# Two-by-two block products of a feed-forward stage: block results combined in TensorE's banks instead of on VectorE, with the products reordered

### What does this kernel compute?

```python
D_MODEL = 1024
BATCH = 1
SEQ = 256
D_FF = 2816

def swiglu(x, w_in, w_out):
    gu = x @ w_in
    g, u = jnp.split(gu, 2, axis=-1)
    return (jax.nn.silu(g) * u) @ w_out

def first_block(...):
    for l in range(DEPTH):
        x = x + 0.5 * swiglu(rms_norm(x, ffn1_norm[l]), ffn1_w_in[l], ffn1_w_out[l])
        x = x + mixer(...)
        x = x + 0.5 * swiglu(rms_norm(x, ffn2_norm[l]), ffn2_w_in[l], ffn2_w_out[l])
    return rms_norm(x, final_norm)
```

### What was edited?

The first product of a group is copied by ScalarE (`seed`) from b_x into b_y, and later products accumulate on both copies, so that three of the four results are complete in a bank, or are once one subtraction is done. ScalarE makes two more copies per group (`second_product`, `hold`), VectorE has two subtractions left of six combinations. Members 1 and 2 of a group change places in time, so do some down units, the loads, and the instruction lists of ScalarE and VectorE, at the start of each stage too. The paired activations get two buffers; the first two turns go through banks acc[2] and acc[3].

```diff
--- before.py
+++ after.py
@@ -67,15 +67,17 @@
 
 
 GROUPS = 3
-SUM_UNITS = ((4, 6, 8, 9, 11, 13, 15), (16, 18, 20, 21, 23, 25, 27), (28, 30, 32, 33, 35, 37, 38))
+SUM_UNITS = ((4, 8, 6, 9, 11, 13, 15), (16, 20, 18, 21, 22, 24, 26), (28, 32, 30, 33, 34, 36, 38))
 PLAIN_UNITS = ((0, 1), (2, 3), (5, 7), (17, 19), (29, 31))
 PLAIN_COLS = (0, 1, 4, 7, 10)
-DOWN_UNITS = (10, 12, 14, 22, 24, 26, 34, 36, 39, 40, 41)
+DOWN_UNITS = (10, 12, 14, 23, 25, 27, 35, 37, 39, 40, 41)
 DOWN_ROWS = (0, 1, 4, 2, 3, 7, 5, 6, 10, 8, 9)
 FFN_UNITS = 42
 LOADED_UNITS = tuple(sorted([u for pair in PLAIN_UNITS for u in pair] + list(DOWN_UNITS) + [g[m] for g in SUM_UNITS for m in (0, 2)]))
-COMBINED = 6
-Z_AT, U_AT, W_AT, UP1_AT, UP0_AT, GATE1_AT = 1, 2, 3, 4, 5, 6
+COMBINED = 2
+UP1_AT, UP0_AT = 1, 2
+COPIES = 3
+SEED_AT, SECOND_AT, HELD_AT = 1, 2, 3
 SUMS = 3
 T1_AT, T2_AT, T3_AT = 1, 2, 3
...
@@ -414,9 +416,9 @@
         squared, last_squared = area(12288, D), area(0, D)
 
 
-        pair_act, q_act = area(12288, TT, BANK), xn[:, 1, 0:BANK].rearrange("p (t c) -> p t c", t=TT)
-        p1 = sb("p1", [P, BANK])
-        zw, up1 = xn[:, 0, 0:BANK], xn[:, 0, BANK:D]
+        pair_acts, q_act = (area(12288, TT, BANK), area(2048, TT, BANK)), xn[:, 1, 0:BANK].rearrange("p (t c) -> p t c", t=TT)
+        held = sb("held", [P, BANK])
+        up0, up1 = xn[:, 0, 0:BANK], xn[:, 0, BANK:D]
         up_k0, up_k1, w_sum, t2 = (area(at, UNIT) for at in (4096, 6144, 8192, 10240))
         x_full = xn[:, :, :].rearrange("p t d -> p (t d)").rearrange("p (k t n) -> p k t n", k=KC, t=TT)
...
@@ -1130,18 +1136,30 @@
 
                 def pair_silu(i, t):
 
-                    if t == 0:
-                        act_e.wait_ge(s.unit_done, unit(0, rnd) + SUM_UNITS[i][2] + 4)
-                    else:
-                        act_e.wait_ge(s.combined, COMBINED * (GROUPS * f + i) + GATE1_AT)
-                    act_e.activation(pair_act[:, t, :], pg[0][0][:, :] if t == 0 else p1[:, :], ACT.Silu, scale=rstd[:, t:t + 1])\
-                        .then_inc(s.silu_ready, 1)
-
-                def first_product(i):
+                    act_e.wait_ge(s.unit_done, unit(0, rnd) + SUM_UNITS[i][(2, 6)[t]] + 4)
+                    act_e.activation(pair_acts[i % 2][:, t, :], pg[0][t][:, :], ACT.Silu, scale=rstd[:, t:t + 1]).then_inc(s.silu_ready, 1)
+
+                def seed(i):
+
+                    act_e.wait_ge(s.unit_done, unit(0, rnd) + SUM_UNITS[i][0] + 4)
                     if i:
                         act_e.wait_ge(s.silu_ready, ACTS * f + 4 + 4 * i)
-                    act_e.wait_ge(s.unit_done, unit(0, rnd) + SUM_UNITS[i][0] + 4)
-                    act_e.activation(p1[:, :], pg[0][0][:, :], ACT.Copy).then_inc(s.p1_sb, 1)
+                    else:
+                        act_e.wait_ge(s.act_ready, ACTS * f + 2)
+                    act_e.activation(pg[0][1][:, :], pg[0][0][:, :], ACT.Copy).then_inc(s.p_copied, 1)
+
+                def second_product(i):
+
+                    act_e.wait_ge(s.unit_done, unit(0, rnd) + SUM_UNITS[i][1] + 4)
+                    if i == 0:
+                        act_e.wait_ge(s.form_lo, FORMS * (f + 1))
+                    else:
+                        act_e.wait_ge(s.act_ready, ACTS * f + 4 + 4 * i)
+                    act_e.activation(up1, pg[0][0][:, :], ACT.Copy).then_inc(s.p_copied, 1)
+
+                def hold(i):
+                    act_e.wait_ge(s.unit_done, unit(0, rnd) + SUM_UNITS[i][3] + 4)
+                    act_e.activation(held[:, :], pg[0][1][:, :], ACT.Copy).then_inc(s.p_copied, 1)
 
                 def form_hi_part(m):
...
@@ -1149,17 +1167,23 @@
 
                 def product_hi(d):
                     act_e.wait_ge(s.actT_tr, STEPS * f + d + 1)
-                    bank = pg[0][1] if d < 2 else (pg[1][1] if d % 3 == 1 else pg[1][0])
+                    bank = acc[2 + d] if d < 2 else (pg[1][1] if d % 3 == 1 else pg[1][0])
                     part = slice(2 * (d % 2), 2 * (d % 2) + 2)
                     act_e.activation(bTh[:, part, :], bank[:, :].rearrange("p (c n) -> p c n", c=2), ACT.Copy).then_inc(s.actT_hi, 1)
 
-                if f > 0:
+                if f == 0:
+                    silu(0, 0)
+                    silu(0, 1)
+                    form_hi_part(0)
+                    form_hi_part(1)
+                    form_hi_part(2)
+                else:
+                    form_hi_part(0)
+                    silu(0, 0)
+                    form_hi_part(1)
+                    form_hi_part(2)
                     loaded_hi(3)
-                form_hi_part(0)
-                silu(0, 0)
-                silu(0, 1)
-                form_hi_part(1)
-                form_hi_part(2)
+                    silu(0, 1)
                 form_hi_part(3)
                 for i in range(GROUPS):
...
@@ -1170,39 +1194,45 @@
                     if i == 0:
                         silu(1, 0)
                         silu(1, 1)
-                    summed_hi(i, 1)
-                    if i:
+                    else:
                         pair_silu(i - 1, 1)
-                    first_product(i)
+                    loaded_hi(SUM_UNITS[i][2])
+                    seed(i)
                     loaded_hi(qb)
                     if i == 0:
                         product_hi(1)
-                    loaded_hi(SUM_UNITS[i][2])
+                    summed_hi(i, 1)
+                    summed_hi(i, 3)
+                    pair_silu(i, 0)
                     silu(2 + i, 0)
-                    summed_hi(i, 3)
-                    loaded_hi(DOWN_UNITS[3 * i])
-                    if i:
+                    if i == 0:
+                        loaded_hi(DOWN_UNITS[0])
+                        silu(2, 1)
+                        summed_hi(0, 4)
+                        second_product(0)
+                        loaded_hi(DOWN_UNITS[1])
+                        hold(0)
+                        up_hi(0)
+                        loaded_hi(DOWN_UNITS[2])
+                        product_hi(2)
+                        summed_hi(0, 6)
+                    else:
+                        summed_hi(i, 4)
+                        second_product(i)
+                        silu(2 + i, 1)
+                        loaded_hi(DOWN_UNITS[3 * i])
+                        hold(i)
                         product_hi(3 * i)
-                    silu(2 + i, 1)
-                    summed_hi(i, 4)
-                    loaded_hi(DOWN_UNITS[3 * i + 1])
-                    if i:
+                        up_hi(i)
+                        loaded_hi(DOWN_UNITS[3 * i + 1])
                         product_hi(3 * i + 1)
-                    up_hi(i)
-                    if i < GROUPS - 1:
+                        summed_hi(i, 6)
                         loaded_hi(DOWN_UNITS[3 * i + 2])
                         product_hi(3 * i + 2)
-                        pair_silu(i, 0)
-                        summed_hi(i, 6)
-                    else:
-                        summed_hi(i, 6)
-                        product_hi(3 * i + 2)
-                        pair_silu(i, 0)
-                loaded_hi(DOWN_UNITS[8])
                 loaded_hi(DOWN_UNITS[9])
                 pair_silu(GROUPS - 1, 1)
+                loaded_hi(DOWN_UNITS[10])
                 product_hi(9)
-                loaded_hi(DOWN_UNITS[10])
                 if f + 1 < len(FFN_STARTS):
                     refill(0, rnd + FFN_ROUNDS)
...
@@ -1636,58 +1666,34 @@
                     v.tensor_tensor(t2, w_sum, up_k1, ALU.add).then_inc(s.w_sum_ready, 1)
 
                 def third_sum(i):
+                    v.wait_ge(s.w_lo_ready, unit(0, rnd) + SUM_UNITS[i][1] + 4)
                     v.tensor_tensor(w_sum, up_k0, up_k1, ALU.add).then_inc(s.w_sum_ready, 1)
...
-                    v.wait_ge(s.p1_sb, GROUPS * f + i + 1)
-                    after(i, 1)
-                    if i == 0:
-                        v.wait_ge(s.form_lo, FORMS * (f + 1))
-                    else:
-                        v.wait_ge(s.act_ready, ACTS * f + 4 + 4 * i - 1)
-                    v.tensor_tensor(zw, pg[0][1][:, :], p1[:, :], ALU.subtract).then_inc(s.combined, 1)
...
                 def combine_up1(i):
-                    after(i, 4, W_AT)
-                    v.tensor_tensor(up1, zw, pg[0][1][:, :], ALU.subtract).then_inc(s.combined, 1)
+                    v.wait_ge(s.unit_done, unit(0, rnd) + SUM_UNITS[i][4] + 4)
+                    v.wait_ge(s.p_copied, COPIES * (GROUPS * f + i) + SECOND_AT)
+                    v.tensor_tensor(up1, up1, pg[0][1][:, :], ALU.subtract).then_inc(s.combined, 1)
 
                 def combine_up0(i):
-                    after(i, 5, W_AT)
-                    v.tensor_tensor(zw, pg[0][0][:, :], zw, ALU.add).then_inc(s.combined, 1)
-
-                def combine_gate1(i):
-                    after(i, 6, U_AT)
-                    v.tensor_tensor(p1[:, :], pg[0][1][:, :], p1[:, :], ALU.add).then_inc(s.combined, 1)
```

(180 more changed lines are left out.)

### Where does the old version spend its time?

One profiled execution on the slowest core, in us unless ns is written; L12 is line 12 of the kernel. 1 busy time (PEld: TensorE's weight loads), 2 busy tenths in 40 slices (PEclk: granted clock), 3 DMA queues, 4 the chain that ended last, 5 costly groups with the idle time before them and its releaser, 6 DMA issues.

```text
span 1589.1 us, 18786 instructions
## 1 busy us (share of the span) xinstructions
PE 1566.1 (99%) x7346; PEld 1295.9 (82%) x7346; DVE 1274.1 (80%) x1181; ACT 902.6 (57%) x1000; POOL 210.2 (13%) x271
## 2 busy tenths in 40 slices
PE   8999999999999999999999999999999999999998
PEld 6788888887888878888888788888878888887886
DVE  7888856679887988875677888778888876898886
ACT  6555545645555545555565555566655556665554
POOL 1132112011000013211201000131100002110000
PEclk9999999999999999999999999999999999999999
DMA  9887665567766778766556776561877565277672
GB/s 309 260 235 215 232 209 165 185 212 214 246 194 176 240 231 242 215 225 211 156 177 212 248 236 211 163 218 54 265 221 231 197 191 170 99 253 228 191 211 92
DMA packets 182415, 327.29 MB, mean 206 GB/s; under 512 B 13028, under 2 KB 77944, under 8 KB 182328
## 3 DMA queue, kind: packets, MB, share of 16 engines
q1 hardware_dynamic: 169064, 300.66, 56.8%
q0 software_dynamic: 12960, 24.94, 8.7%
q10 hardware_dynamic: 304, 0.50, 0.1%
HBM read 322.88 MB, written 2.88 MB: 205 GB/s over the span
## 4 chain that ended last, share of the span: by engine, by line
PE 90%; DVE 6%; ACT 2%; issue 1%; POOL 1%; POOLq 0%; DVEq 0%; ACTq 0%
PE pg L2254 18%; PE pg L2256 18%; PE pg L2255 18%; PE acc L2254 10%; PE acc L2256 10%; PE acc L2255 10%; DVE wlo L1614 2%; PE pg L2375 2%; PE pg L2267 1%; DVE xn L1708 1%; DVE xn L1700 1%; DVE work L1639 1%; ACT whi L1098 1%; POOL ms L799 1%; ACT work L1015 0%
## 5 line engine op out<-in xcount | busy, mean ns | idle before, releaser
L2254 PE MATMUL pg<-whi,xTh 128*128 128x512 f32 (+1 forms) x1096 | 436.8, 399 | 0.1
L2256 PE MATMUL pg<-whi,xTl 128*128 128x512 f32 (+1 forms) x1096 | 426.7, 389 | 0.0
L2255 PE MATMUL pg<-wlo,xTh 128*128 128x512 f32 (+1 forms) x1096 | 426.2, 389 | 0.0
L1614 DVE TENSOR_TENSOR wlo<-raw,whi 128x2048 fp32r<-128x2048 f32 x143 | 328.8, 2299 | 51.0 <-ACT whi L1098 48.7
L1098 ACT ACTIVATE whi<-raw 128x2048 fp32r<-128x2048 f32 x143 | 274.1, 1917 | 150.1 <-PE pg L2256 81.9
L1512 DVE TENSOR_TENSOR wlo<-raw,whi 128x2048 fp32r<-128x2048 f32 (+1 forms) x87 | 198.6, 2283 | 59.4 <-ACT whi L1008 59.1
L2254 PEld LDWEIGHTS pg<-whi,xTh 128*128 128x128 f32 x1096 | 206.4, 188 | 43.7 <-DVE xTl L1527 1.4
L2256 PEld LDWEIGHTS pg<-whi,xTl 128*128 128x128 f32 x1096 | 206.1, 188 | 42.8
L1614 DVE TENSOR_TENSOR wlo<-work,whi 128x2048 fp32r<-128x2048 f32 x90 | 208.3, 2314 | 39.1 <-ACT whi L1098 39.1
L2255 PEld LDWEIGHTS pg<-wlo,xTh 128*128 128x128 f32 x1096 | 206.5, 188 | 40.3 <-issue 1.0
L2254 PE MATMUL acc<-whi,bTh 128*128 128x512 f32 (+1 forms) x572 | 227.7, 398 | 8.0 <-DVE wlo L1614 8.0
(11 more groups left out here) (276 smaller groups left out, 1955.0 us busy)
## 6 DMA issues: line engine op xcount, KB each, us to landing
raw<-in_ffn_w_in SPq DMA_DIRECT2D x124, 512.0 KB, 5.5
raw<-in_ffn_w_out SPq DMA_DIRECT2D x88, 512.0 KB, 4.6
raw<-in_mix_w_in SPq DMA_DIRECT2D x64, 512.0 KB, 4.6
raw<-in_w_gate_up SPq DMA_DIRECT2D x64, 512.0 KB, 5.5
work<-in_ffn_w_in SPq DMA_DIRECT2D x48, 512.0 KB, 5.7
raw<-in_w_down SPq DMA_DIRECT2D x44, 512.0 KB, 4.4
work<-in_ffn_w_in POOLq DMA_DIRECT2D x24, 512.0 KB, 9.5
raw<-in_w_in SPq DMA_DIRECT2D x24, 512.0 KB, 5.3
```

The costliest lines, as they stand in the source:

```text
L1614: v.tensor_tensor(wlo[:, u % SLOTS, :], source, f32(whi[:, u % SLOTS, :]), ALU.subtract).then_inc(s.w_lo_ready, 1)
L2254: pe.matmul(dst, xh, wh, start=first and i == 0, stop=False, skip_group_check=onto)
L2255: pe.matmul(dst, xh, wl, start=False, stop=False, skip_group_check=onto)
L2256: mm = pe.matmul(dst, xl, wh, start=False, stop=last and i == len(pairs) - 1, skip_group_check=onto)
```

### What were the times without the change?

| | |
|---|---|
| time, median of 3 runs | 1592.42 us (1591.45 to 1592.46) |
| profiled execution, its own time | 1590.86 us |
| its span in the trace | 1589.1 us |
| TensorE matmul busy | 1566.1 us (99%), 7346 instructions |
| VectorE busy | 1274.1 us (80%) |
| ScalarE busy | 902.6 us (57%) |
| granted TensorE clock | 0.998 |
| high half of a unit from `raw` (ScalarE) | 1917 ns, 143 times |
| low half of a unit from `raw` (VectorE) | 2299 ns, 143 times |
| sum of two weight blocks (VectorE) | 2.28 us |
| copy of a 128x512 bank (ScalarE) | 0.60 us |
| combination of a 128x512 bank (VectorE) | 0.69 us |
| silu, product of a 128x256 tile | 0.47 us, 0.48 us |

### What happened to the run time?

Slower: a run takes 1.7% more time than it did.

The changed kernel takes 1618.81 us (median of four runs, 1617.49 to 1619.29) against 1591.93 us: ratio 1.017, 95% interval 1.0153 to 1.0188, so 27 us slower.

The account below looks back on a forecast made before the run. The prediction took TensorE to bound the kernel: 1592.4 + 15 (later stage starts) - 1 (first stage) + 8 (copies into held) = 1614 us. Allowing for some absorbed lateness it said 1611 us, range 1600 to 1621.

Parts of the forecast that it names:

- TensorE as the bound, with at most 14.5 us to win: Whole kernel: TensorE busy 1566.1 of 1589.1 us; removing four VectorE instructions per group can return at most 14.5 us.
- Start of the five later stages: transposes 3.4 us later by adding up the chain: Start of later stages: product(0,1) stands behind a chain of forms and unit 3's split, ready 3.4 us later.
- the 1423.4: Predicted time at which product(0,1) is ready at a later stage's start, instead of 1420.0.
- Second sum costs about 1.0 us more per stage: Later stages: VectorE runs late and has its second sum (2.28 us) ahead of unit 5, costing about 1.0 us more.
- Net 3.1 us per later stage, 15 us in all, the copies apart: Five later stages: later start plus second sum, less the old 1.33 us down-product wait; 3.1 us each, 15 us.
- The first stage gains about 1 us: Very first stage: gains about 1 us of its 3.5 us wait, since VectorE stays full there.
- Copy into held, 0.67 us twelve times, 8 us: Groups 1 and 2: copy, hand-over and weight load between same-bank products, partly covered by four transposes; 0.67 us twelve times.
- The weight load of 0.19 us: Groups 1 and 2: weight load added to the copy and hand-over of about 1.05 us; transposes cover 0.58.
- Nothing else should wait: Rest of the kernel: no further waits, since ScalarE has room for two more copies of 0.6 us per group.
- The sum: Whole kernel: 1592.4 + 15 - 1 + 8 = 1614 us, then stated as 1611 us.
- the 3 us taken off because part of the lateness may be absorbed: Whole kernel: forecast lowered from 1614 to 1611 us because part of the stage starts' lateness may be absorbed.

### Why was the prediction right, and where its terms were off?

**The main cause.** The kernel became 27 us slower (1591.9 to 1618.8 us) because of two changes in the order of VectorE's and ScalarE's instruction lists at the start of the feed-forward stages, not because results are combined in TensorE's banks. One puts the split of weight unit 3 (making its high and low half) behind the forms (the sums of activation blocks), so the first transposes of the five later stages wait up to 3.9 us. The other, in all six stages, puts the second weight sum of the first group, 2.28 us, ahead of two products on VectorE that TensorE needs some 6 us after that sum starts. With both orders put back and the combination left in the banks the kernel took 1596.0 us, so 22.8 of the 27 us are theirs. They overlap: the start lists put back alone gave 1612.5, the sum put back alone 1616.2 us.

| | start lists new | start lists old |
|---|---|---|
| second sum early | 1618.8 | 1612.5 |
| second sum late | 1616.2 | 1596.0 |

In one serial list a delay that lets the consumer fall back covers the next one; repairing either alone gives 2.6 or 6.3 us, both 22.8. These kernels were timed in three series, in which the kernel before took 1591.9, 1592.6 and 1591.6 us, so a difference of 1 us between them means nothing. In the old kernel, with no result combined in a bank, the new start lists alone cost 22 us (1614.8 against 1592.6).

**TensorE as the bound, with at most 14.5 us to win.** Right. VectorE's 38 us less bought only the waits at the first down products, 8.0 us; with both orders back these were 0.

**Start of the five later stages: transposes 3.4 us later by adding up the chain.** Right, and the main term: the wait rose from 0.59 to 3.9 us in four stages (+3.3) and to 2.7 in one. The durations listed add up to 8.8 us from 1414.4, so to 1423.2 and 3.2 us; the 1423.4 was a small slip. Moving the product alone ahead of the split left 1617.5 us, with the wait at unit 3 instead, so the split is the link that counts.

**Second sum costs about 1.0 us more per stage.** Near: 1.3 to 1.4 us where TensorE was kept at full clock by filler matmuls, 2.55 us where the first delay was absent. The sum stands ahead of the products of the second column block. Only one of the five later stages of the changed kernel shows it as a wait (1.33 us); in the four others TensorE was slowed by its clock in that time.

**Net 3.1 us per later stage, 15 us in all, the copies apart.** Undersized, mostly in two stages. The stages grew by 4.5, 3.9, 8.0, 6.0 and 4.3 us, of which the copies are 0.88 each; the rest is 3.6, 3.1, 7.1, 5.2 and 3.4 us, 22.3 in all. Missing were TensorE's clock and, in the fourth stage, an overlap with GpSimd that is told below. After standing still for 3.9 us TensorE ran at 1.2 GHz for 3.4 us (6.8 us in the fifth stage), where the kernel before stayed at 2.4 GHz. "TensorE: Matmul & The Clock Gate" (Part 1) of the Trainium skill says that the clock is set "based on how busy the PE has been recently"; this trace agrees, clock 0.50 right behind the stall. A stretch of 3.4 us takes 1.7 us from TensorE, but what that costs depends on who is waited for next. With the stall filled with matmuls the stretches at the stage starts were gone, yet the second, fourth and sixth stages took the same time within 0.1 us, because a wait for VectorE's list came up instead; only the fifth gained the 1.7 us of its second 3.4 us (278.5 to 276.9), and the third 0.8 us that no run explains. In the old kernel with only the start lists changed nothing stood in for it, and the second and fourth stages grew by 4.9 us, 3.3 of wait and 1.6 of clock.

**The first stage gains about 1 us.** Wrong in sign: it lost 1.5 us (184.2 to 185.7), 0.9 of it the copies. The 3.5 us at its first transposes and 1.3 us at its first down product went, but 3.8 us at the low half of unit 4, which the first product of the first group needs, and 1.2 us at the plain block came: VectorE's list stayed full, as the prediction said, and only the place of the wait moved.

**Copy into held, 0.67 us twelve times, 8 us.** Right in mechanism, oversized. ScalarE copies a bank into SBUF (`held`) between two products that use that bank. From the four transposes ahead of the copy's consumer to the next four TensorE needs 6.43 us instead of 5.99, so 0.44 us, 5.3 us in all. With half the copy it was 6.21 us: the copy is on the path. The weight load of 0.19 us that was added to the chain is not seen: the load and the matmul behind the copy both start at 492.97 in the second stage, 0.05 us behind the copy's end.

**Nothing else should wait.** Missed one. In the fourth stage a VectorE split took 6.00 us instead of 2.29, while GpSimd multiplied two rows of gains for 3.40 us; TensorE waited 2.2 us and ran at half clock behind it, and the stretch between two turns around it took 9.96 us instead of 6.43, so 3.5 us. The kernel before has the same GpSimd product, but there it fell mostly on instructions of VectorE that read a bank; the new timing moved it onto a split that reads only SBUF. In the kernel with both orders put back, the GpSimd product cut to 8 columns brought the stage from 334.1 to 331.7 us. The section "SBUF: two separate sides" of "SBUF — State Buffer" in the Trainium skill describes this pair of engines as sharing a port that one instruction holds for its whole length when VectorE has two SBUF inputs, and gives it to whichever starts first; the length agrees, 2.29 + 3.40 = 5.69 of the 6.00 us, but not the order, as the split is recorded 0.44 us ahead of the GpSimd product that held it up. Records of GpSimd are rough, so who held what is not shown; that the product stretched the split is.

**The sum.** The terms made 1614 us, 5 us low, and the 1611 us that was said, 8 us low: the 3 us taken off because part of the lateness may be absorbed went the wrong way. Behind the 5 us stand larger errors against each other. By the profiled runs the later stages were 7 us too cheap and the first stage, its copies apart, 1.6 us, while the copies were 3 us too dear. That the time lies inside the range rests on the start of the stages, which was priced for the right reason, and for a few us on luck.

**What is left of the idea.** With both orders back, the second and sixth stages take 331.7 and 272.2 us against 331.6 and 272.1: removing four VectorE instructions per group and adding two copies on ScalarE is neutral. The 0.88 us of the two copies and about 0.35 us at the plain block take back what the down product gave, 1.33 us. The other 0.3% is the GpSimd overlap in the fourth stage (2.4 us) and 0.6 to 0.9 us more in each of the first, third and fifth stages, which no run isolates.

### What carries over to other kernels?

When TensorE is 99% busy, a saving on another engine is worth only the waits that name it; price the new instruction order first, by adding durations down each list from the point where the list starts to the instruction that TensorE waits for. Delays in one serial list cover each other, so test them in a two-by-two of kernels: one repair alone can look almost worthless (2.6 us, hardly above the noise) where both together are the case (22.8 us). Before a copy is put between two products on the same bank, look for what TensorE can do meanwhile; four transposes covered a little over half of the copy and its hand-over.

### What did the hardware show that was not expected?

- At every stall of 3.9 us the clock fell to 1.2 GHz for 3.4 us (twice 6.8 us), a stretch that began between 1.5 us before the stall's end and 1.5 us behind it. Behind shorter stalls this came and went: none followed the 2.7 us stall in the changed kernel, but one did in the old kernel with the new start lists and in the changed kernel with the second sum put back; behind stalls of 2.55 us two of five stages had one; behind the 2.2 us stall of the fourth stage it came in some kernels and not in others. Where VectorE is the next to be waited for, the lost clock costs little: with the stalls filled the whole kernel gained 1.8 us.
- One GpSimd product of 3.40 us stretched a VectorE subtraction with both inputs in SBUF from 2.29 to 6.00 us, although by the records the subtraction had begun 0.44 us earlier. The same product stretched a subtraction that it overlapped for 0.5 us from 2.29 to 2.67 us, and left one that reads a bank at 0.69 us.
